# Recurrence and attention of a hybrid decoder layer in one stage of shared rounds

### What is the reference?

```python
h = rmsnorm(x, mix_norm_g)
cols = h @ w_in                          # 1024 -> 1792 recurrence + 672 latent + 2048 gates
y_rw = rwkv7_mix(c_rw, ...)              # 8 heads of 64
#   per token: sa = S @ -kk; S = S * decay + sa (kk*a) + v k; y = S @ r
#   then group norm, bonus, gate
y_mla = mla_mix(c_q, c_kv, c_kr, ...)    # 8 heads, causal softmax attention
#   q, k, v from latents; s = q k^T (nope + rope); softmax(s * scale) @ v
merged = gate_rw * (y_rw @ w_branch_rw) + gate_mla * (y_mla @ w_branch_mla)
x = x + merged @ w_out
x = x + hier_moe(rmsnorm(x, ffn_norm_g), ...)   # 32 experts, 2 per token
return rmsnorm(x, final_norm_g)
```

### What was edited?

The stages are now norm, lat, mix, gate, out. In mix, each round also holds attention work: a list made ahead puts up to two score units in a round (1.36 on average while the recurrence runs, 2 before and after), the exponentials in the same round, the values in the next; PE takes the scores first in each round and the values last, and ACT takes the first exponential first and the second near the end. Recurrence blocks are 256 tokens by two pairs of heads; the lora projections move into the rounds. The ring "m" has three banks, outputs one, the chain one, scores two, attention outputs one. hT is stored to DRAM in the norm stage and read back by blocks in mix, and in full at the start of gate; both branch results go to DRAM in mix and are read in gate. The weights of the recurrence load in the lat stage; the value projections move from lat to mix, one pair of heads at a time.

```diff
-NPT = 6
-LAG = 3
+NPT = 4
+MIX0 = -18
+MIX1 = 214
...
+def _attention_rounds():
+    at, G, credit = [], MIX0 + 3, 0.0
+    while len(at) < 320:
+        credit = min(3.0, credit + (2.0 if G < 0 or G >= 192 else 1.36))
+        for k in range(2):
+            n = len(at)
+            if n < 320 and credit >= 1.0 and not (k and ATT_UNITS[n][2] == 0):
+                at.append(G)
+                credit -= 1.0
+        G += 1
...
+    for n, (h, qt, kb) in enumerate(ATT_UNITS):
+        G = at[n]
+        rounds[G]["s"].append(n)
+        rounds[G + 1]["p"].append(n)
...
-        self.R_m = Ring("m", B[3:8])
-        self.R_y = Ring("y", B[1:3])
-        self.R_s = Ring("s", B[0:4])
-        self.R_o = Ring("o", B[4:6])
-        self.R_q = Ring("q", B[6:8])
+        self.R_m = Ring("m", B[2:5])
+        self.R_y = Ring("y", B[1:2])
+        self.R_s = Ring("s", B[5:7])
+        self.R_o = Ring("o", B[7:8])
...
-    STAGES = [(b, s) for b in range(NB) for s in ("norm", "rwkv", "lat", "attn", "gate", "out")] + [(0, "experts"), (0, "final")]
+    STAGES = [(b, s) for b in range(NB) for s in ("norm", "lat", "mix", "gate", "out")] + [(0, "experts"), (0, "final")]
...
+    def store_h(self, e, b, t8):
+        e.wait_ge(*self.T.at("hT", b * 16 + 2 * t8 + 1))
+        e.dma_start(out=self.hTs[b, t8], in_=self.hT[:, t8 * 2048:(t8 + 1) * 2048]).then_inc(*self.T.dma(f"hT_out{t8 % 4}", ("hTs", b, t8)))
...
+        def project(ws, t8, key):
+            hTv = self.hTm[t8 % 2][:].rearrange("p (c t) -> p c t", c=8)
+            pt = self.take(e, R, key)
+            for x in range(2):
+                for c in range(8):
+                    ins = e.matmul(out=pt[:, x * 256:x * 256 + 256], lhsT=ws[x][:, c, :], rhs=hTv[:, c, :], start=c == 0, stop=c == 7)
+            ins.then_inc(*inc("rwkv_pe", key))
...
+        for front, level, chain, ys, post, lora, att in self.rounds():
+            for n in att["s"]:
+                self.pe_scores(e, b, n)
...
+            self.pe_heads(e, b, att)
+            for n in att["p"]:
+                self.pe_values(e, b, n)
...
+    def sp_gate(self, e, b):
+        dma = self.T.dma
+        for tt in range(4):
+            for u in (2 * tt, 2 * tt + 1):
+                e.dma_start(out=self.hTg[:, u * 2048:(u + 1) * 2048], in_=self.hTs[b, u]).then_inc(*dma(f"hg_in{tt}", *([("hg", b, tt)] if u % 2 else [])))
+            for u in (2 * tt, 2 * tt + 1):
+                e.dma_start(out=self.yrw[:, u * 1024:(u + 1) * 1024], in_=self.yrws[b, u]).then_inc(*dma(f"yg_in{tt}"))
+                e.dma_start(out=self.yml[:, u * 1024:(u + 1) * 1024], in_=self.ymls[b, u]).then_inc(*dma(f"yg_in{tt}", *([("yg", b, tt)] if u % 2 else [])))
```

More of the change, by code:

```diff
@@ L146, with put @@
 PV_NAMES = ["pv_mu", "pv_rw", "pv_g1", "pv_gq", "pv_gkv", "pv_g2"]
+ATT_UNITS = [(h, qt, kb) for h in range(8) for qt in range(4) for kb in range(4 * qt + 4)]
+ATT_AT = {u: n for n, u in enumerate(ATT_UNITS)}
+def _attention_rounds():
[8 more added lines that the diff above has]
+        G += 1
+    rounds = {G: {kind: [] for kind in ("s", "p", "q", "k", "v", "os", "inv", "nm", "out", "w")} for G in range(MIX0, MIX1)}
+    room = {G: HEAD_ROOM[G % 12] if -12 <= G < 192 else 2 for G in range(MIX0, MIX1)}
+    def put(kind, item, G, step):
+        while room[G] == 0:
+            G += step
+        room[G] -= 1
+        rounds[G][kind].append(item)
+    for n, (h, qt, kb) in enumerate(ATT_UNITS):
+        G = at[n]
+        rounds[G]["s"].append(n)
+        rounds[G + 1]["p"].append(n)
+        if kb == 0 and qt == 0 and 1 <= h < 7:
+            rounds[G + 1]["w"].append(h + 1)
+        if kb == 4 * qt + 3:
+            for k, kind in enumerate(("os", "inv", "nm", "out")):
+                rounds[G + 1 + k][kind].append((h, qt))
+    for n, (h, qt, kb) in enumerate(ATT_UNITS):
+        if kb == 0:
+            put("q", (h, qt), max(MIX0, at[n] - 2), -1 if at[n] - 2 > MIX0 else 1)
+    for tt in range(4):
+        put("k", (0, tt), MIX0 + tt, 1)
+        put("v", (0, tt), MIX0 + 1 + tt, 1)
+    for n, (h, qt, kb) in enumerate(ATT_UNITS):
+        G = at[n]
+        if qt == 3 and kb % 4 == 3:
+            if h < 7:
+                put("k", (h + 1, kb // 4), G + 1, 1)
+            if h % 2 and h < 7:
+                put("v", (h // 2 + 1, kb // 4), G + 2, 1)
+    return rounds
+HEAD_ROOM = (1, 1, 2, 2, 1, 0, 2, 2, 1, 0, 1, 2)
+ATT_ROUNDS = _attention_rounds()
 class Ticks:
@@ L273, in place @@
         m = Mem(nc, "p", lo, hi)
-        self.hT = m.new("hT", 8 * T, BF16)
-        self.yrw = m.new("yrw", 4 * T, BF16)
+        self.CQN = m.new("CQN", 3 * T, BF16)
+        self.CKVN = m.new("CKVN", 2 * T, BF16)
+        self.KROT = m.new("KROT", T, BF16)
+        self.TAB = m.new("TAB", T, BF16)
+        self.wv = m.new("wv", 1024, BF16)
         mix0 = m.at
         m = Mem(nc, "a", mix0, hi)
+        self.hT = m.new("hT", 8 * T, BF16)
+        self.TAB2 = m.new("TAB2", 2 * T, BF16)
+        self.wlat = [m.new(f"wlat{i}", 3072, BF16) for i in range(2)]
+        self.m_t = [m.new(f"t{i}", 512, F32) for i in range(4)]
+        self.m_i = m.new("ti", 512, I32)
+        self.m_s = [m.new(f"s{i}", 512, F32) for i in range(2)]
+        self.m_r = m.new("rr", 512, F32)
+        self.m_b = m.new("rb", 512, F32)
         self.a_x = [m.new(f"x{i}", D, F32) for i in range(3)]
@@ L309, in place @@
         self.TT = [m.new(f"TT{i}", 512, BF16) for i in range(2)]
-        self.GC = [m.new(f"GC{i}", 16, F32) for i in range(3)]
-        self.S = m.new("S", 128, F32)
+        self.GC = [m.new(f"GC{i}", 8, F32) for i in range(3)]
+        self.S = [m.new(f"S{i}", 128, F32) for i in range(2)]
         self.tmp = m.new("tmp", 128, F32)
@@ L420, in pe @@
             self.enter(e, n)
-            {"norm": self.pe_norm, "rwkv": self.pe_rwkv, "lat": self.pe_lat, "attn": self.pe_attn, "gate": self.pe_gate, "out": self.pe_out,
+            {"norm": self.pe_norm, "lat": self.pe_lat, "mix": self.pe_mix, "gate": self.pe_gate, "out": self.pe_out,
              "experts": self.pe_experts, "final": self.none}[s](e, b)
@@ L427, in act @@
             self.enter(e, n)
-            {"norm": self.act_norm, "rwkv": self.act_rwkv, "lat": self.act_lat, "attn": self.act_attn, "gate": self.act_gate, "out": self.act_out,
+            {"norm": self.act_norm, "lat": self.act_lat, "mix": self.act_mix, "gate": self.act_gate, "out": self.act_out,
              "experts": self.act_experts, "final": self.act_final}[s](e, b)
@@ L435, in dve @@
             self.enter(e, n)
-            {"norm": self.dve_norm, "rwkv": self.dve_rwkv, "lat": self.dve_lat, "attn": self.dve_attn, "gate": self.dve_gate, "out": self.dve_out,
+            {"norm": self.dve_norm, "lat": self.dve_lat, "mix": self.dve_mix, "gate": self.dve_gate, "out": self.dve_out,
              "experts": self.dve_experts, "final": self.dve_final}[s](e, b)
@@ L443, in pool @@
             self.enter(e, n)
-            {"norm": self.none, "rwkv": self.pool_rwkv, "lat": self.pool_lat, "attn": self.pool_attn, "gate": self.pool_gate, "out": self.pool_out,
+            {"norm": self.none, "lat": self.pool_lat, "mix": self.pool_mix, "gate": self.pool_gate, "out": self.pool_out,
              "experts": self.pool_experts, "final": self.pool_final}[s](e, b)
@@ L451, in sp @@
             self.enter(e, n)
-            {"norm": self.sp_norm, "rwkv": self.none, "lat": self.sp_lat, "attn": self.none, "gate": self.none, "out": self.sp_out,
+            {"norm": self.sp_norm, "lat": self.sp_lat, "mix": self.sp_mix, "gate": self.sp_gate, "out": self.sp_out,
              "experts": self.sp_experts, "final": self.sp_final}[s](e, b)
@@ L506, in sp_norm @@
             e.dma_start(out=self.a_x[i % 3][:], in_=self.x[g * 128:(g + 1) * 128, :]).then_inc(*self.T.dma(f"x_in{i % 3}", ("x", g)))
+            if i % 2 == 1 and i >= 5:
+                self.store_h(e, b, i // 2 - 2)
+        self.store_h(e, b, 6)
+        self.store_h(e, b, 7)
+        for t8 in range(8):
+            e.wait_ge(*self.T.at("hTs", b, t8))
+    def store_h(self, e, b, t8):
+        e.wait_ge(*self.T.at("hT", b * 16 + 2 * t8 + 1))
+        e.dma_start(out=self.hTs[b, t8], in_=self.hT[:, t8 * 2048:(t8 + 1) * 2048]).then_inc(*self.T.dma(f"hT_out{t8 % 4}", ("hTs", b, t8)))
     def act_norm(self, e, b):
@@ L558, in take @@
         return pt
[L562 to L576, removed]
@@ L1154, in sp_lat @@
     def sp_lat(self, e, b):
+        for t8 in range(2):
+            e.dma_start(out=self.hTm[t8][:], in_=self.hTs[b, t8]).then_inc(*self.T.dma(f"hm_in{t8}", ("hm", b, t8)))
         for tt in range(4):
@@ L1234, in act_lat @@
                 prev = k
-        V = self.V[:].rearrange("p (i r k d) -> p i r k d", i=16, r=4, k=3)
-        for i in range(16):
-            e.wait_ge(*at("v", b, i))
-            e.activation(out=V[:, i, :, 0::2, :], in_=R.bank(("v", b, i))[:, :].rearrange("p (r k d) -> p r k d", r=4, k=2), func=AF.Copy).then_inc(*inc("lat_act", ("vs", b, i), ("free", "all", ("v", b, i))))
```

(198 more changed lines are left out.)

1301 lines of the change are left out of this document (570 added, 731 removed).

### Where does the old version spend its time?

How to read it: one execution, slowest core, us unless ns; L and a number is a source line. 1 busy time by engine, 2 the same in 40 slices (tenths; PEclk the granted TensorE clock), 3 DMA queues, 4 the chain that set the end, 5 groups by cost and what they waited for, 6 DMA issues and landing times.

```text
span 3422.1 us, 69913 instructions; the slowest of 8 cores (3363.7 to 3422.1 us)
## 1 busy us (share of the span) xinstructions
PE 2258.8 (66%) x22589; PEld 1185.1 (35%) x22799; DVE 1641.5 (48%) x2924; ACT 1526.1 (45%) x2920; POOL 748.1 (22%) x1037
## 2 busy tenths in 40 slices
PE   3676777437888995256777752788799814888810
PEld 2344444313333442134444440333344402444400
DVE  4555556553332343455565647343234523344468
ACT  3554545224884332244454532478633302444433
POOL 1223232100001101122332310000010114444344
PEclk9887887569999998578888765999899956999955
DMA  7434221101003459452322111010135866776679
GB/s 146 58 57 57 58 57 40 26 7 12 7 5 36 44 159 97 89 91 57 66 50 58 39 20 31 7 12 6 19 38 106 160 46 234 257 242 226 212 242 332
DMA packets 179674, 299.95 MB, mean 88 GB/s; under 512 B 115555, under 2 KB 124259, under 8 KB 173184
## 3 DMA queue, kind: packets, MB, share of 16 engines
q0 software_dynamic: 129728, 172.43, 25.2%
q1 hardware_dynamic: 49600, 123.02, 15.1%
HBM read 409.85 MB, written 117.74 MB: 154 GB/s over the span
## 4 chain that ended last, share of the span: by engine, by line
PE 48%; DVE 14%; issue 13%; DMA 11%; ACT 9%; POOL 2%; POOLq 1%; DVEq 1%; another core or an unknown queue 1%; SPq 1%; ACTq 0%; PEldq 0%
PE ps L1441 7%; PE ps L678 5%; DMA g_x<-x 4%; PE ps L1365 4%; PE ps L1354 3%; PE ps L1821 3%; DMA e_W<-wbf,e_WI 3%; PE ps L1844 2%; DMA e_XA<-x1s 2%; PE ps L1451 2%; PE ps L1446 2%; DMA a_x<-x 2%; PE ps L1342 1%; PE ps L1525 1%; PE ps L738 1%
## 5 line engine op out<-in xcount | busy, mean ns | idle before, releaser
L1376 ACT ACTIVATE m_PT<-ps 128x512 bf16<-128x512 f32 (+3 forms) x640 | 291.2, 541 | 79.3 <-PE ps L1356 56.1
L1365 PE MATMUL ps<-m_PT,m_V 128*128 128x512 bf16 (+3 forms) x618 | 218.3, 356 | 64.3 <-ACT m_PT L1376 48.3
L1441 PE MATMUL ps<-p_hT,g_wg 128*128 128x512 bf16 x1000 | 233.8, 384 | 24.5 <-DMA g_wbm<-w_bml 22.9
L678 PE MATMUL ps<-p_hT,r_wrkv 128*128 128x512 bf16 x708 | 226.5, 476 | 20.5 <-issue 16.6
L1354 PE MATMUL ps<-m_QT,m_KT 128*128 128x512 bf16 (+3 forms) x634 | 219.8, 354 | 9.4 <-DVE m_yml L1410 7.0
L1821 PE MATMUL ps<-e_W,e_XT 128*128 128x512 bf16 x722 | 185.6, 397 | 44.7 <-DMA e_W<-wbf,e_WI 31.3
L1482 DVE SCALAR_TENSOR_TENSOR g_t<-g_t,ps 128x512 f32<-128x512 f32 x128 | 88.0, 688 | 217.0 <-PE ps L1446 200.4
L1469 ACT ACTIVATE g_t<-ps 128x512 f32<-128x512 f32 x128 | 76.3, 597 | 216.6 <-PE ps L1441 204.8
L1955 DVE CAST e_Y<-ps 128x512 bf16<-128x512 f32 x95 | 65.7, 692 | 192.4 <-PE ps L1844 137.8
L1854 ACT ACTIVATE e_XT<-ps 128x1024 bf16<-128x1024 bf16 x95 | 97.3, 1024 | 123.6 <-issue 58.5
L1441 PEld LDWEIGHTS ps<-p_hT,g_wg 128*128 128x128 bf16 x1024 | 101.1, 99 | 146.8 <-issue 28.7
(11 more groups left out here) (319 smaller groups left out, 5754.1 us busy)
## 6 DMA issues: line engine op xcount, KB each, us to landing
wbf<-w_all POOLq DMA_DIRECT2D x32, 1536.0 KB, 11.0
ysd<-e_Y SPq DMA_DIRECT2D x95, 256.0 KB
a_x<-x SPq DMA_DIRECT2D x32, 512.0 KB, 4.7
g_x<-x SPq DMA_DIRECT2D x32, 512.0 KB
x1s<-o_acc SPq DMA_DIRECT2D x32, 512.0 KB, 9.7
e_XA<-x1s SPq DMA_DIRECT2D x32, 512.0 KB, 13.8
out<-f_OT SPq DMA_DIRECT2D x32, 512.0 KB
g_wg<-w_in POOLq DMA_DIRECT2D x32, 256.0 KB, 4.8
```

The source lines that it names most:

```text
L678: ins = e.matmul(out=pt[:, :], lhsT=w[:, c, :], rhs=hTv[:, c, tt * 512:(tt + 1) * 512], start=c == 0, stop=c == 7)
L1365: e.matmul(out=po[:, c0:512], lhsT=V[:, kb, h // 2, h % 2 * 64:h % 2 * 64 + 128], rhs=self.PT[n % NPT][:, c0:512], start=kb == 0, stop=kb ...
L1376: e.activation(out=self.PT[n % NPT][:, c0:512], in_=self.R_s.bank(("s", b, n))[:, c0:512], func=AF.Exp, scale=ATT_SCALE).then_inc(*inc("at ...
L1441: ins = e.matmul(out=pt[:, :], lhsT=w[:, c, :], rhs=hTv[:, c, sl], start=c == 0, stop=c == 7)
```

### How fast was the old version?

| | |
|---|---|
| time, median of 3 | 3390.98 us (3383.93 to 3395.02) |
| span of the profiled execution (slowest core, core 4) | 3422.1 us |
| PE / PEld / DVE / ACT / POOL busy | 66% / 35% / 48% / 45% / 22% |
| granted clock, cores 0 to 7 | 0.826 to 0.833 |
| chain that ended last, by engine | PE 48%, DVE 14%, issue 13%, DMA 11%, ACT 9% |

### What was predicted before the run?

The recurrence was taken as bound by its rounds' order, with PE the longest engine once attention joins. Saving 260 us, less 50, plus 25, gives about 230 us net: 3165 us predicted, range 3040 to 3370.

### What happened to the run time?

Slower: a run takes 9.0% more time than it did.

The changed kernel took 3695.4 us (median of 4 runs, 3671.28 to 3719.29), the kernel before 3393.0 us in the same comparison: 1.090 times the time, 95% interval 1.083 to 1.096. It is slower by 9%, where 7% faster was forecast. The profiled execution of the changed kernel has a span of 3717.7 us (core 5). PE is busy for 66% of it, DVE 47%, ACT 45%: the shares of before, over a span 296 us longer.

The account below looks back on a forecast made before the run.

Parts of the forecast that it names:

- PE's work in the shared stage: Recurrence and attention laid together: PE work about 400 + 226 us plus 10 us of value projections, 2.75 us per round.
- the 226 us put in for attention: Attention stage of the kernel before: PE busy 226 of 285 us, added to the recurrence's PE work of about 400.
- A round takes 3.2 us, 740 us for the stage: Shared stage: 232 rounds at 3.2 us, between PE sum 2.75 and old 3.75; saves 130 us per sequence.
- PE's waits to be filled by attention's matmuls: Shared stage: attention's scores and values fill waits of the recurrence's chain, though not all waits were expected to go.
- the waits that it looked at: Recurrence before: PE waits on the chain of small steps, 38.0 us for the cast of U in 429 us.
- The three banks were named as the way to end slower: Shared stage: rounds become PE round trips with DVE and ACT queues, 3.9 us or more; chance of slower 0.19.
- The 3490 us forecast for this way: Whole kernel, if three banks make rounds take 3.9 us or more and the shared stage cost 905 us.
- Recurrence and attention took 870 us before: Kernel before: recurrence (about 85 to 670 us) and attention (about 785 to 1073 us), some 870 us per sequence.
- the forecast gain: Laying recurrence and attention together saves 130 us per sequence, 260 in all; net gain about 230 us.
- The gate's read-back costs 20 us per sequence: Gate stage start: reading back 8 MB in 512 KB pieces, against some 24 us of PE work, costs 20 us.
- Norm 5 us longer, latent stage 10 to 15 us shorter: Norm's end waits 5 us for last stores; earlier weight loads and moved value projections give back 10 to 15 us.
- Table loads: Shared stage on ACT: tanh comes in every block beside logarithms; each table load is 1.28 us.

### Why was the prediction wrong?

The main cause: in the shared stage the ring of PSUM banks for all products but scores, attention outputs and the chain has three banks where the recurrence had five. Each bank must be emptied by ACT or DVE, whose queues are in order and now hold attention's work too, and PE, also in order, waits for it. The number that shows it: with attention's value products left out, a fourth bank alone cut the stage of the first sequence from 834 to 726 us and that of the second from 838 to 726, with the same instructions on every engine; in the first sequence 76 of the 107 us by the traces were idle time of PE, the rest the same matmuls at a granted clock of 0.86 instead of 0.81. With all work, a fourth bank taken from the scores still gave back 34 and 32 of the 113 and 119 us that the stage had grown.

Point by point, for one sequence:

- *PE's work in the shared stage, forecast at 2.75 us per round or about 640 us:* it was busy 641 us in the 927 of the stage, and luck had a part in the match. Of the 226 us put in for attention, 45 belonged to the end of the latent stage and the start of the gate stage; attention's own were 181. About as much came on top in the shared stage, 25 us of it in the recurrence: 434 us with five banks and no attention, against 409 before.
- *A round takes 3.2 us, 740 us for the stage:* this step failed. It took 4.0 us, 927 us in all. The forecast took PE's waits to be filled by attention's matmuls, and left room for 100 us of idle time; there were 286. Only the waits that it looked at, those on the small steps U, SB and XB of the state chain, went from 98 us to next to nothing, and that is not all attention's doing: with attention left out, three banks instead of five already cut the wait for U from 78 to 20 us. In their place came 180 us in the eight largest waits for banks.
- *The three banks were named as the way to end slower, at 3.9 us per round:* that mechanism happened. It got a chance of 0.19, though the trace of before already held its sign: with five banks PE waited 29 us for the banks that DVE's writes of r_zr and r_zk empty. The 3490 us forecast for this way were too low by 205: a round took 4.0 us and not 3.9, and the stages replaced had taken 814 us and not 870.
- *How the 113 us arise:* the recurrence in its new blocks without attention took 609 us with five banks (588 before) and 684 with three. With attention on three banks the same stretch took 922, so attention cost 238 us inside the shared rounds (its value projections, 7 us of PE before, among them), against 226 in a stage of its own. Sharing hid none of it: PE's idle time grew from 224 to 286 us when attention came in. The new shape of the recurrence cost 21 us, the lost banks 75, and the overlap that was to pay for them was zero or less. That banks have a large part in this is shown by the fourth one, without value products, which took PE's idle time from 257 to 181 us. How much overlap enough banks would give with all work stays open: with a fourth bank taken from the scores the stage, at 888 and 889 us, was still 74 and 83 us longer than the two stages before. Nor was another order of ACT's work in a round tried, with the copies that empty banks ahead of the exponentials.
- *Recurrence and attention took 870 us before:* mis-sized. The latent stage ends at 828 us, not 785, and the sum is 588 + 226 = 814, so 56 us per sequence of the forecast gain did not exist.
- *The gate's read-back costs 20 us per sequence:* the size was 31, and the reason was another. It is not the reading of the normed input hT that PE waited for but the small weight pieces from the other queue, 29 to 34 us instead of 5. With the read-back put behind the first column's weights PE started 13 to 16 us sooner and then did wait for hT; what is left of the 31 us, by difference some 15 to 18, is an estimate of the read-back's own price.
- *Norm 5 us longer, latent stage 10 to 15 us shorter:* 240 to 235 us together in the first sequence, 258 to 263 in the second, so nothing on average. The value projections had been the last 7 us of the latent stage.
- *Table loads:* the 16 of the recurrence stage (20.6 us) became 48 in the shared stage, 61.6 us of ACT's time; ACT still was busy for only 536 of 927 us. In one traced round a load of 1.28 us stood, with other work of ACT, ahead of a copy that empties a bank, and PE waited 2.53 us for that copy; what the loads cost the stage was not measured apart.

The Trainium skill says in "Trainium Kernel Development and Optimization", Best Practices, to mind PSUM pressure, as tiling speeds up TensorE and not the emptying of PSUM. No run here changes the tiling; that emptying PSUM can hold a stage up agrees with this case, where the instructions were the same and one bank more was worth 108 us.

### What carries over to other kernels?

Two stages that each leave an engine idle can be laid together only if what they share has room for both. Count PSUM banks first: for each product, how long from the matmul to the end of the copy that frees it, on in-order queues, with the other stage's work in them; if the ring then forces PE to wait, the overlap is lost though every engine has idle time. In the view of waits, look for a matmul that waits for an instruction that writes none of its operands: here each of the eight largest was a wait for a bank, and the code says which. See it in the kernel before, 29 us here, and take it as what may grow. And a large load that starts with a stage can delay small ones on another queue, here from 5 to some 30 us: order what is needed first.

### What did the runs show of the hardware?

- Weight pieces of 128 and 256 KB through GpSimd's queue landed in 5 us alone, and in 29 to 34 us while SyncE's queue read back 8 MB and the core's queues together moved 242 GB/s; with the large reads held back until the first column's weights had landed, they took 8 to 13 us. The Trainium skill, "DMA: Bandwidth & Descriptors", Queues, rings and completion order, says that each DMA engine serves its queues in turn, a packet at a time. The traces fit that, but no run here separates it from a limit in memory.
- Granted clock: attention's stage alone had 0.95, the recurrence 0.77, the shared stage 0.83. Without value products it was 0.86 with four banks, where PE was busy for 75% of the stage, and 0.81 with three, where it was busy for 69%.
